# Turning the gated activations on VectorE in 32x32 blocks instead of on TensorE, for the middle chunks of each feed-forward layer

## The edit

For chunks 1 to 9 of each feed-forward layer VectorE turns `hid` in 16 instructions right after it has made it. Each instruction takes a band of 32 partitions and every fourth block of 32 columns, of both token tiles and both halves of 128 columns (2x2 blocks, 128 elements per partition), and writes the turned blocks to another band of 32 partitions of `hid_t`, a place of 512 floats per partition in the mixers' scratch `mix`, which no feed-forward layer used. ScalarE and VectorE take `ht_hi` and `ht_lo` from `hid_t` in SBUF and not from bank 6. ScalarE there waits by `hid_turned` and by `used`, the end of the down product that still reads the old `ht_hi`. Chunks 0 and 10 are transposed by TensorE as before.

```diff
--- before.py
+++ after.py
@@ -155,7 +155,8 @@
         up_done = sem("up_done")
         gate_ready = sem("gate_ready")
         hid_ready = sem("hid_ready")
-        ht_done = sem("ht_transposed")
+        hid_turned = sem("hidden_turned_by_dve")
+        ht_done = sem("end_chunks_hidden_transposed")
         ht_hi_done = sem("ht_hi_done")
         ht_lo_done = sem("ht_lo_done")
         out_done = sem("out_product_done")
@@ -228,6 +229,8 @@
             return ht_hi[:, :, :], ht_lo[:, :, :]
 
 
+        hid_t = mix[:, 2112:2112 + 2 * SEQ]
+
         beside = (ht_hi[:, :, :], ht_lo[:, :, :])
         first_half = (bt_hi[:, 0:2, :], bt_lo[:, 0:2, :])
         second_half = (bt_hi[:, 2:4, :], bt_lo[:, 2:4, :])
@@ -493,8 +496,14 @@
                         nc.scalar.activation(gate[:, tt, :], b[:, 0:CH], ACT.Silu, scale=stat[:, 2, tt:tt + 1]).then_inc(gate_ready, 1)
 
                 def ht_high(c):
-                    act.wait_ge(ht_done, c + (NCH * f + 1))
-                    nc.scalar.activation(hidden_parts(c)[0], bank[6][:, :].rearrange("p (k q) -> p k q", k=2),
+                    by_pe = isinstance(c, int) and c in (0, NCH - 1)
+                    if by_pe:
+                        act.wait_ge(ht_done, 2 * f + (1 if c == 0 else 2))
+                    else:
+                        act.wait_ge(hid_turned, c + (NCH - 2) * f)
+                        act.wait_ge(used, c * SLOTS + (base + 2))
+                    src = bank[6][:, :] if by_pe else hid_t
+                    nc.scalar.activation(hidden_parts(c)[0], src.rearrange("p (k q) -> p k q", k=2),
                                          ACT.Copy).then_inc(ht_hi_done, 1)
 
                 def step(c):
@@ -922,9 +931,21 @@
                         nc.vector.scalar_tensor_tensor(out=hid[:, tt, :], in0=b[:, CH:2 * CH], scalar=stat[:, 2, tt:tt + 1],
                                                        in1=gate[:, tt, :], op0=ALU.mult, op1=ALU.mult).then_inc(hid_ready, 1)
 
+                def turn_hidden(c):
+
+                    dve.wait_ge(hid_ready, c * TT + (TT * NCH * f + TT))
+                    for i in range(4):
+                        for j in range(4):
+                            src = hid[32 * i:32 * i + 32, :, :].rearrange("p t (q j b) -> p t q j b", q=2, j=4)[:, :, :, j, :]
+                            dst = hid_t[32 * j:32 * j + 32, :].rearrange("p (q t i b) -> p t q i b", q=2, t=TT, i=4)[:, :, :, i, :]
+                            ins = nc.vector.transpose(dst, src)
+                    ins.then_inc(hid_turned, 1)
+
                 def ht_low(c):
+                    by_pe = isinstance(c, int) and c in (0, NCH - 1)
                     dve.wait_ge(ht_hi_done, c + (NCH * f + 1))
-                    nc.vector.tensor_tensor(hidden_parts(c)[1], bank[6][:, :].rearrange("p (k q) -> p k q", k=2),
+                    src = bank[6][:, :] if by_pe else hid_t
+                    nc.vector.tensor_tensor(hidden_parts(c)[1], src.rearrange("p (k q) -> p k q", k=2),
                                             hidden_parts(c)[0].bitcast(F32), ALU.subtract).then_inc(ht_lo_done, 1)
 
                 def ahead(j, c):
@@ -937,6 +958,8 @@
                     ahead(2, c)
                     ahead(3, c)
                     hidden(c)
+                    if not (isinstance(c, int) and c == NCH - 1):
+                        turn_hidden(c)
                     ahead(4, c)
 
                 split_lo(base + 2, (base + 2) % SLOTS)
@@ -1549,13 +1572,11 @@
                 def step(c):
                     up(c)
                     down(c - 1, c * SLOTS + (base + 1), (base + 4) % SLOTS)
-                    turn_hidden(c)
 
                 last = NCH - 1
                 up(0)
                 up(1, lambda: turn_hidden(0))
                 down(0, base + 4, (base + 4) % SLOTS)
-                turn_hidden(1)
                 with pe.Fori(2, last) as c:
                     step(c)
                 up(last)
```

## The computation

```python
def rms_norm(x, g):
    xf = x.astype(jnp.float32)
    y = xf * lax.rsqrt(jnp.mean(xf * xf, axis=-1, keepdims=True) + EPS)
    return (y * g.astype(jnp.float32)).astype(x.dtype)

def swiglu_2(h, w_up, w_down):
    gate, up = jnp.split(h @ w_up, 2, axis=-1)
    return (jax.nn.silu(gate) * up) @ w_down
...
        x = x + 0.5 * swiglu_2(rmsnorm(x, n1), wu1, wd1)
```

## Baseline

| | |
|---|---|
| median of 3 runs | 2152.81 us (2152.16 to 2153.26) |
| profiled execution | 2151.35 us, span 2149.5 us |
| granted TensorE clock | 0.996 of full speed |
| TensorE matmul (PE) busy | 2104.5 us, 98% of the span |
| VectorE (DVE) busy | 1212.9 us, 56% |
| ScalarE (ACT) busy | 1012.0 us, 47% |
| GpSimd (POOL) busy | 99.5 us, 5% |
| chain that ended last | PE 91%, DVE 3%, ACT 3%, issue 2%, DMA 1% |
| transposes of `hid` (L1545) | 352 of them: 4 for each of 88 chunks |

### One profiled run, no edit

How to read it: one execution, slowest core, us unless ns; L and a number is a source line. 1 busy time by engine, 2 the same in 40 slices (tenths; PEclk the granted TensorE clock), 3 DMA queues, 4 the chain that set the end, 5 groups by cost and what they waited for, 6 DMA issues and landing times.

```text
span 2149.5 us, 26389 instructions
## 1 busy us (share of the span) xinstructions
PE 2104.5 (98%) x10090; PEld 1749.4 (81%) x10090; DVE 1212.9 (56%) x1267; ACT 1012.0 (47%) x1208; POOL 99.5 (5%) x102
## 2 busy tenths in 40 slices
PE   7999999999999999999999998999999999999998
PEld 6888887888888888788888877878888888878887
DVE  4545766545554666655465557546455545676554
ACT  5445554444534555544454456335444444555443
POOL 1000100000100010000010002110001000020000
PEclk9999999999999999999999999999999999999999
DMA  7554544555655444455565533215555555434552
GB/s 287 191 195 157 189 145 151 201 195 181 250 182 195 161 173 156 153 200 194 181 217 179 195 137 137 98 40 196 185 185 179 211 188 183 160 117 181 179 195 98
DMA packets 53600, 376.12 MB, mean 175 GB/s; under 512 B 6368, under 2 KB 6384, under 8 KB 8864
## 3 DMA queue, kind: packets, MB, share of 16 engines
q1 hardware_dynamic: 50976, 364.93, 47.3%
q0 software_dynamic: 2560, 10.29, 1.5%
HBM read 374.15 MB, written 1.05 MB: 175 GB/s over the span
## 4 chain that ended last, share of the span: by engine, by line
PE 91%; DVE 3%; ACT 3%; issue 2%; DMA 1%; POOL 0%; SPq 0%; POOLq 0%; ACTq 0%; DVEq 0%
PE bank L1445 28%; PE bank L1447 27%; PE bank L1446 27%; PE bank L1545 2%; PE bank L1454 1%; DVE w_lo L880 1%; ACT w_hi L452 1%; DMA w_raw<-weights_dram 1%; PE bank L1648 1%; PE bank L1633 0%; DVE mix L1004 0%; PE bank L1849 0%; PE bank L1860 0%; PE bank L1859 0%; DMA x<-x_dram 0%
## 5 line engine op out<-in xcount | busy, mean ns | idle before, releaser
L880 DVE TENSOR_TENSOR w_lo<-w_raw,w_hi 128x2048 fp32r<-128x2048 f32 x345 | 791.6, 2297 | 508.3 <-ACT w_hi L518 326.0
L1445 PE MATMUL bank<-w_hi,xt_hi 128*128 128x512 f32 x1888 | 754.6, 400 | 6.2 <-DVE w_lo L880 3.2
L1447 PE MATMUL bank<-w_hi,xt_lo 128*128 128x512 f32 x1888 | 738.6, 391 | 0.0
L1446 PE MATMUL bank<-w_lo,xt_hi 128*128 128x512 f32 x1888 | 736.9, 390 | 0.0
L518 ACT ACTIVATE w_hi<-w_raw 128x2048 fp32r<-128x2048 f32 x192 | 366.8, 1911 | 196.8 <-PE bank L1447 196.4
L1445 PEld LDWEIGHTS bank<-w_hi,xt_hi 128*128 128x128 f32 x1888 | 355.8, 188 | 77.2 <-DVE w_lo L880 4.9
L1447 PEld LDWEIGHTS bank<-w_hi,xt_lo 128*128 128x128 f32 x1888 | 355.1, 188 | 76.6
L1446 PEld LDWEIGHTS bank<-w_lo,xt_hi 128*128 128x128 f32 x1888 | 356.1, 189 | 70.1
L452 ACT ACTIVATE w_hi<-w_raw 128x2048 fp32r<-128x2048 f32 x153 | 291.6, 1913 | 116.3 <-PE bank L1447 102.4
L1445 PE MATMUL bank<-w_hi,ht_hi 128*128 128x512 f32 x672 | 263.4, 392 | 2.8 <-DVE ht_lo L1331 1.5
L1447 PE MATMUL bank<-w_hi,ht_lo 128*128 128x512 f32 x672 | 262.4, 390 | 0.0
(11 more groups left out here) (250 smaller groups left out, 1459.5 us busy)
## 6 DMA issues: line engine op xcount, KB each, us to landing
w_raw<-weights_dram SPq DMA_DIRECT2D x345, 1024.0 KB, 4.8
mix<-a_b_gate_dram POOLq DMA_DIRECT2D x4, 1024.0 KB, 15.2
mix<-a_pool_mean_dram POOLq DMA_DIRECT2D x2, 768.0 KB, 6.3
w_raw<-weights_dram SPq DMA_DIRECT2D x4, 256.0 KB, 6.6
out_dram<-xn SPq DMA_DIRECT2D x2, 512.0 KB, 2.6
x<-x_dram SPq DMA_DIRECT2D x2, 256.0 KB, 4.7
x<-x_dram SPq DMA_DIRECT2D x1, 512.0 KB, 7.9
mix<-a_pool_w_dram POOLq DMA_DIRECT2D x2, 256.0 KB, 3.6
```

What stands on the lines that cost most here:

```text
L880: nc.vector.tensor_tensor(w_lo[s][:, :], w_raw[s][:, :], w_hi[s][:, :].bitcast(F32), ALU.subtract).then_inc(lo_done, 1)
L1445: nc.tensor.matmul(out, a_hi, b_hi, start=start, stop=False)
L1446: nc.tensor.matmul(out, a_hi, b_lo, start=False, stop=False)
L1447: return nc.tensor.matmul(out, a_lo, b_hi, start=False, stop=stop)
```

## Forecast, written ahead of the run

The prediction took TensorE to bound the feed-forward chunks: 2152.8 us less 72 x 0.44 = 31.7 us of transposes gives 2121.1 us, with VectorE's turns hidden in slack. It predicted 2121 us, range 2118 to 2131 us.

## On the chip

Faster: a run takes 1.5% less time than it did.

The kernel with the change takes 2118.61 us (median of 4 runs, 2117.53 to 2121.48) against 2152.48 us before: a ratio of 0.9846, 95% interval 0.9834 to 0.9858. It is 33.9 us faster. The profiled execution took 2118.18 us, with a span of 2116.4 us.

What follows compares the result with a forecast made beforehand.

Steps and rivals of the forecast that it cites:

- The mechanism: Feed-forward chunks: TensorE is busy for all 16.81 us of the period, so removing four transposes per chunk shortens it to 16.37 us.
- the main term: TensorE's four transposes, 0.44 us per chunk with nothing overlapping, go for chunks 1 to 9 of eight layers: 31.7 us saved.
- the price of a turn: VectorE's added block turns: about 0.3 us each, 4 to 5 us for 16 per chunk as an upper estimate.
- the other side: Slower case: turns cost 0.6 us, VectorE bounds at 18.05 us per chunk, about 2242 us; break-even 0.52 us; slower 0.06.
- VectorE's share: VectorE's work per feed-forward chunk with the turns added: about 13 of 16.37 us.
- Where the slack lies: Weight part behind the turns keeps some 2.5 us to spare, turned activations are wanted a chunk later; TensorE should not wait.

## Afterwards

### Why the prediction was right, and where its numbers were off

The forecast was 2121 us, 31.7 us faster; 2118.6 us were measured, 33.9 us faster. The mechanism was the right one; the size of the main term, the price of a turn and the rule for the other side were off. The time came out at the lower edge of the stated range (2118 us), and still nearer to the forecast than the terms deserve: the main term was 3.6 us too small, and losses of 0.9 us in the feed-forward layers and 1.9 us in a mixer, which the forecast did not have, took most of that back. That they nearly cancel is luck.

**TensorE's queue sets the time, and the four transposes per chunk stood in it with nothing beside them.** Right, and the main cause of the result: the kernel is faster because TensorE no longer makes these transposes. Each chunk took 16.81 us before and 16.32 us after, with TensorE busy for all of it both times. With the transposes put back on TensorE and VectorE's turns kept, the kernel took 2153.6 us (beside 2151.95 us for the kernel before) and the chunk 16.81 us; with neither engine transposing chunks 1 to 9 it took 2117.0 us and the chunk 16.32 us. The gain goes and comes with TensorE's transposes, whatever VectorE does.

**Their size, 72 x 0.44 = 31.7 us.** This term was too small. The four transposes cost 0.49 us: the 0.44 us in the chain, and about ten matmuls behind them at 0.231 us instead of 0.227 us. The prediction had counted that surplus as part of the 72 matmuls of a chunk and took 16.37 us for the new period; it is 16.32 us. 72 x 0.49 = 35 us, of which the eight feed-forward layers gave 34.4 us. The missing part is mostly the third layer's, where weights come late and the turns keep TensorE from making up for it (3.82 us instead of 4.40 us; with the turns left out the layer gave 4.82 us). The start gave 0.6 us that have nothing to do with the change (with the transposes back on TensorE it was as short), and the delta rule and retention mixer took 1.9 us back, where TensorE's clock was at its lower level at other moments (last section). That makes the 33.1 us between the two spans.

**The turns' price, 4 to 5 us per chunk as an upper estimate, less if they follow closely.** It measured 5.08 us: 303 ns for one and 316 ns from one start to the next, so that following closely made them no cheaper. The estimate's own parts, 1 ns per element and 0.2 us fixed, give 0.33 us for one and 5.2 us for 16. That would have held as an upper estimate; the stated 4 to 5 us lay just below the measured price. VectorE's share came out as forecast, 13.12 of 16.32 us against "about 13". The Trainium skill, in "VectorE: DVE Perf Modes", section "The three transpose paths", gives VectorE's transpose 311 ns for 128x128 elements of bf16, in independent blocks of 32x32. The trace comes near it for one instruction (303 ns with 128 float32 elements in each of 32 partitions), and the full transposition of a chunk's `hid`, 128x512 elements, takes 16 of them here.

**Where the slack lies: the weight part behind the turns has about 2.5 us to spare, the turned activations far more.** Right. The part ended 2.3 us before TensorE wanted it and the activations 7 us before. With eight more turns, 6.6 us in all, the middle chunks still ran at 16.32 us, and the kernel took 2127.2 us because TensorE waited in the first chunks of the layers. There VectorE is behind, and the slack is smaller than the prediction had for every chunk: the step from chunk 1 to chunk 2 took 15.08 us with 16 turns and 15.78 us with 24.

**The other side: with 9.6 us of turns VectorE's total becomes the bound, 2242 us, break-even at 0.52 us per turn.** This step was wrong in its rule. With 32 turns per chunk, which took 8.18 us, VectorE was busy for only 16.13 us and yet the period was 17.33 us and the kernel took 2211.8 us. What binds first is a loop: the Silu of the gate half, the product `hid`, the turns, the weight part behind them, half an up product, the next gate, which is 9.15 us and the turns. By this sum, which is an estimate from the kernel with 32 turns, TensorE starts to wait in every steady chunk once the turns take 16.32 - 9.15 = 7.2 us (0.45 us each), and at the layers' openings from 15.08 - 9.15 = 5.9 us. The 4.4 us that a layer gains would be used up at some 7.5 us of turns (0.47 us each; with T for the turns, 8 x (T - 7.2) + (T - 5.9) = 4.4), and not at the 0.52 us of the prediction. At its 9.6 us the loop would be 18.75 us, not 18.05 us.

### What to carry to other kernels

When one engine is busy through the whole period, work in its queue is worth its full time and even 5 us on a half-idle engine may replace 0.5 us of it; what matters is which buffer the moved work delays, so follow the operation behind it to the instant at which the full engine wants its result. Compute the limit of such a move from the loop of dependences that passes through the moved work, not from the busy total of the engine that takes it. The edges of a layer have less slack than its middle: 24 turns were free in every steady chunk, and yet the kernel took 8.6 us more than with 16, 7.3 us of it at the opening steps of the layers.

### What the runs showed of the hardware

- **Transposes slow the matmuls behind them.** Four float32 transposes of 128x128 are followed by some ten matmuls at 0.231 us instead of 0.227 us, also where no other engine reads the transposes' bank. What in TensorE does this was not tried.
- **A turn's price depends on its neighbour.** Sixteen turns that each change the partition band they write take 316 ns from start to start and 303 ns each. In pairs that read the same source and write the same band the second takes 260 ns and the pair 510 ns. Whether the source or the band makes the difference was not tried.
- **TensorE's clock fell at the entry of the delta rule and retention mixer in every kernel, but at another moment.** TensorE has gaps there around the norm and the transposes of `x`. The windows view, before and then after:

```profile
1270.00:1274.00 4.00, 2.21 (x10) 1.85 (x11) 3.77 (x15) 3.93 (x15) 0.00 (x0) 0.75 0.00 0
1274.00:1278.00 4.00, 4.00 (x36) 3.69 (x36) 0.77 (x4) 2.71 (x2) 0.00 (x0) 1.00 0.00 0
```

```profile
1248.00:1252.00 4.00, 1.53 (x12) 1.33 (x13) 4.00 (x16) 4.00 (x15) 0.00 (x0) 1.00 0.00 0
1252.00:1256.00 4.00, 4.00 (x24) 3.97 (x23) 0.58 (x3) 2.51 (x2) 0.00 (x0) 0.57 0.02 4
```

Before, the granted clock was down (0.75 in the stretch; 1.00 is the upper level of 2.4 GHz) while TensorE was idle for nearly half of the stretch, and full again when the matmuls began: 36 in 4 us. In windows of 2 us the low part lies on the transposes (0.51 from 1270 to 1272 us). After, it was full in the gap and at 0.57 in the matmuls: 24 in 4 us. Of the 1.9 us that the mixer took more, 1.2 us lie in its first 49 us; another 0.5 us lie at a later gap, where the clock was down in both kernels and came back later after the change (0.64 from 1319.3 to 1321.3 us, against 0.93 at the same place before). Where the transposes on TensorE were put back, the mixer took 199.6 us, as before with 199.7 us; in the changed kernel and the ones with no, 24 and 32 turns it took 201.1 to 202.6 us. One profile of each does not say how often the clock falls this way, nor what moves it. The Trainium skill, in "TensorE: Matmul & The Clock Gate", Part 1, says that the gate follows its own clock and not the start of the kernel's work, so that the moment of the change shifts. The traces agree in this: beside the same gap the clock was low at different moments, and the mixer's time differed by up to 3.0 us. The kernel with 32 turns shows it within one execution: at the openings of six of its layers TensorE waits 1.9 to 2.0 us for a weight part, and behind this wait the clock fell in four of them (0.59 to 0.63 over 4 us) and stayed at 1.00 in two.
